# First turned probabilities copied earlier, second ones turned later, sparse scores behind the values of block 1

**Trace summary.** One profiled execution on the slowest core, in us unless ns is written; L12 is line 12 of the kernel. 1 busy time (PEld: TensorE's weight loads), 2 busy tenths in 40 slices (PEclk: granted clock), 3 DMA queues, 4 the chain that ended last, 5 costly groups with the idle time before them and its releaser, 6 DMA issues.

```text
span 307.1 us, 4357 instructions
## 1 busy us (share of the span) xinstructions
PE 291.0 (95%) x1528; PEld 243.9 (79%) x1528; DVE 233.8 (76%) x472; ACT 163.9 (53%) x284; POOL 70.6 (23%) x116
## 2 busy tenths in 40 slices
PE   7999999999999599899999999999999959999992
PEld 7799877888878478688888988778887748888892
DVE  4755789898989948875993786878897897689533
ACT  5978665555283829502675755473635754662101
POOL 6359400311306011001061740011330410110001
PEclk9999999999999989999999999999999997999998
DMA  7999949567829966995049796937677595767011
GB/s 251 372 363 393 384 152 362 189 122 220 240 103 203 276 188 189 236 260 176 1 134 376 235 351 171 389 116 194 218 144 254 81 345 131 267 103 170 2 68 68
DMA packets 87605, 65.25 MB, mean 213 GB/s; under 512 B 55584, under 2 KB 64544, under 8 KB 87584
## 3 DMA queue, kind: packets, MB, share of 16 engines
q1 hardware_dynamic: 87296, 64.72, 69.3%
q10 hardware_dynamic: 288, 0.26, 0.3%
HBM read 57.11 MB, written 7.86 MB: 212 GB/s over the span
## 4 chain that ended last, share of the span: by engine, by line
PE 78%; DVE 10%; ACT 4%; DMA 4%; issue 2%; SPq 1%; POOLq 0%; DVEq 0%; POOL 0%; ACTq 0%
PE bank_a L481 16%; PE bank_a L486 16%; PE bank_a L490 15%; PE bank_a L638 7%; PE bank_s L638 6%; PE bank_a L498 3%; PE bank_o L615 3%; ACT xt_pbuf L851 3%; DVE xt_pbuf L1157 2%; DMA pT<-turned 2%; DVE w_lo L1008 2%; DVE xt_pbuf L1173 1%; PE bank_t L460 1%; PE bank_s L579 1%; DMA w_raw<-in_w_in 1%
## 5 line engine op out<-in xcount | busy, mean ns | idle before, releaser
L1008 DVE TENSOR_TENSOR w_lo<-w_raw,w_hi 128x2048 fp32r<-128x2048 f32 (+1 forms) x46 | 99.2, 2163 | 17.9 <-ACT w_hi L780 17.7
L780 ACT ACTIVATE w_hi<-w_raw 128x2048 fp32r<-128x2048 f32 (+1 forms) x46 | 81.9, 1784 | 27.3 <-PE bank_a L490 18.3
L481 PE MATMUL bank_a<-w_hi,h_hi 128*128 128x512 f32 (+1 forms) x272 | 72.9, 390 | 0.0
L486 PE MATMUL bank_a<-w_hi,h_lo 128*128 128x512 f32 (+1 forms) x272 | 70.7, 382 | 0.0
L490 PE MATMUL bank_a<-w_lo,h_hi 128*128 128x512 f32 (+1 forms) x272 | 69.8, 378 | 0.0
L486 PEld LDWEIGHTS bank_a<-w_hi,h_lo 128*128 128x128 f32 x272 | 50.3, 190 | 9.9
L490 PEld LDWEIGHTS bank_a<-w_lo,h_hi 128*128 128x128 f32 x272 | 49.9, 188 | 9.5
L481 PEld LDWEIGHTS bank_a<-w_hi,h_hi 128*128 128x128 f32 x272 | 48.8, 190 | 10.8 <-issue 2.6
L1452 POOL TENSOR_TENSOR rt<-nat,tab 128x256 f32<-128x256 f32 x10 | 8.6, 862 | 103.7 <-ACT nat L835 103.6
L851 ACT ACTIVATE xt_pbuf<-xt_pbuf,st 128x128 f32<-128x128 f32 (+1 forms) x48 | 21.2, 442 | 19.1 <-DVE st L1157 19.1
L835 ACT ACTIVATE nat<-bank_a,st 128x512 f32<-128x512 f32 x20 | 13.6, 685 | 30.7 <-PE bank_a L490 30.7
(11 more groups left out here) (195 smaller groups left out, 428.1 us busy)
## 6 DMA issues: line engine op xcount, KB each, us to landing
w_raw<-in_w_in SPq DMA_DIRECT2D x30, 1024.0 KB, 6.8
w_raw<-in_w_out SPq DMA_DIRECT2D x8, 1024.0 KB, 8.3
w_raw<-in_w_in SPq DMA_DIRECT2D x8, 584.0 KB, 7.4
turned<-mixn SPq DMA_DIRECT2D x36, 128.0 KB, 2.7
prm<-in_rows SPq DMA_DIRECT2D x2, 705.0 KB, 7.8
w_raw<-in_w_in SPq DMA_DIRECT2D x2, 512.0 KB, 6.4
xres<-in_x SPq DMA_DIRECT2D x2, 512.0 KB, 9.4
dqT<-turned SPq DMA_DIRECT2D x2, 512.0 KB, 5.8
```

The costliest lines, as they stand in the source:

```text
L481: pe.matmul(bank, h_hi[:, HALF * half + kk, tok], whi[:, kk, :], start=half == 0 and kk == 0, stop=False)
L486: pe.matmul(bank, h_lo[:, HALF * half + kk, tok], whi[:, kk, :], start=False, stop=False)
L780: act.activation(unit(w_hi, u), unit(raw, u), ACT.Copy).then_inc(hi_done.sem, 1)
L1008: dve.tensor_tensor(unit(w_lo, u), unit(raw, u), unit(w_hi, u).bitcast(F32), ALU.subtract).then_inc(lo_done.sem, 1)
```

**Starting point.**

| what | before |
|---|---|
| median of 3 runs | 308.77 us (308.38 to 310.21) |
| the profiled execution's own time | 308.85 us |
| its span | 307.1 us |
| mean granted TensorE clock | 0.984 of full |
| TensorE busy | 291.0 us (95%) |
| VectorE busy | 233.8 us (76%) |
| ScalarE busy | 163.9 us (53%) |
| GpSimd busy | 70.6 us (23%) |
| share of TensorE in the chain that ended last | 78% |
| VectorE, DMA, ScalarE in that chain | 10%, 4%, 4% |

**Task.**

```python
def hybrid_layer(x, ...):
    h = rms_norm(x, pre_w)
    dq, dk, dv, dg, sq, sk, sv, sg, iq, ik, iw = split(h @ w_in)   # 4680 columns
    # rotary on dq, dk, sq, sk, iq, ik
    # A: differential attention, 4 heads, two 64-wide maps each, causal
    oa = (softmax(q1 k1) - lam * softmax(q2 k2)) @ dv
    oa = rms_norm(oa) * (1 - lambda_init) * silu(dg)
    # B: sparse attention, 4 heads of 128, the 64 best causal keys by an indexer
    score = sum_h relu(iq_h . ik) * iw_h ; keep = top_k(score, 64)
    ob = softmax(sq sk over keep) @ sv * silu(sg)
    return x + rms_norm(concat(oa, ob) @ w_out)
```

**Change tried.** On TensorE the wait for the third combining and the turn of those probabilities (`T_PD1B`) go from ahead of the values of block 0 to behind `second(17)`. The values of block 1 go from behind the sparse scores (12, 13, 14) to ahead of them. On VectorE the copy of `T_PD1A` and the transpose of the sparse keys go to directly behind the copy of `T_PD0`, ahead of the masks of scores 10 and 11. The two rounds of `choose` go behind those masks, the last single round behind `split_lo(18)`. The transpose of the first sparse probabilities (`turn_probs(PS0, 12)`) goes ahead of `gate_diff(0)`.

```diff
                 second(16)
                 first(17)
 
-                pe.wait_ge(combined.sem, combined.at(layer, 3))
-                turn_probs(T_PD1B, 10, 1, 2)
                 pe.wait_ge(t_drained.sem, t_drained.at(layer, T_PD0 + 1))
                 values(0, 0, v_diff, [[slot(0, h)] for h in range(HEADS)], place(layer, DV, 0) + 1)
                 second(17)
+
+                pe.wait_ge(combined.sem, combined.at(layer, 3))
+                turn_probs(T_PD1B, 10, 1, 2)
                 first(18)
+                pe.wait_ge(t_drained.sem, t_drained.at(layer, T_PD1B + 1))
+                values(1, 1, v_diff, [[slot(1 + h // 2, 2 * (h % 2) + t) for t in range(2)] for h in range(HEADS)],
+                       place(layer, DV, 1) + 1)
 
                 pe.wait_ge(sq_landed.sem, sq_landed.at(layer, sq_landed.per_layer))
                 pe.wait_ge(sk_landed.sem, sk_landed.at(layer, sk_landed.per_layer))
                 dsa_scores(12, 0, range(HEADS))
                 dsa_scores(13, 1, (0, 1))
                 dsa_scores(14, 1, (2, 3))
-                pe.wait_ge(t_drained.sem, t_drained.at(layer, T_PD1B + 1))
-                values(1, 1, v_diff, [[slot(1 + h // 2, 2 * (h % 2) + t) for t in range(2)] for h in range(HEADS)],
-                       place(layer, DV, 1) + 1)
                 second(18)
                 turn_mix(T_MD0, 0, 0)
                 first(19)
@@ -1289,25 +1290,25 @@
                 turn_squares(1, 4, sq_squares.sem)
                 combine(8, 1, 2, 0)
                 split_lo(layer, 17)
-                choose(1, 2)
                 drain(T_PD0, pT[:, 0, :])
+                drain(T_PD1A, pT[:, 1, :])
+                dve.wait_ge(sq_put.sem, sq_put.at(layer, 16 * SQUARES))
+                turn_squares(0, 5, sk_squares.sem)
                 mask_scores(10, 1, 2, causal[:, :])
                 mask_scores(11, 1, 2, causal[:, :])
-                dve.wait_ge(sq_put.sem, sq_put.at(layer, 16 * SQUARES))
-                turn_squares(0, 5, sk_squares.sem)
-                drain(T_PD1A, pT[:, 1, :])
-                choose(1, 1)
+                choose(1, 2)
                 combine(10, 1, 2, 2)
                 split_lo(layer, 18)
+                choose(1, 1)
                 mask_unchosen(1)
                 drain(T_PD1B, pT[:, 2, :])
                 split_lo(layer, 19)
                 mask_scores(12, 0, 4, work[0][:, :])
                 mask_scores(13, 1, 2, work[1][:, :])
                 mask_scores(14, 1, 2, work[1][:, :])
+                turn_probs(PS0, 12)
 
                 gate_diff(0)
-                turn_probs(PS0, 12)
                 split_lo(layer, 20)
                 turn_probs(PS1, 14)
                 dve.wait_ge(subln_ready.sem, subln_ready.at(layer, 1))
```

**Outcome.** Change in run time: +0.9%.

The changed kernel took 312.56 us (median of 20 runs, 309.58 to 313.99), the kernel before 309.91 us (20 runs, 307.00 to 311.71). The ratio is 1.009, with a 95% interval of 1.0063 to 1.0117: 2.65 us slower. Ratios in this document are of fast runs alone; one run of the study was slow, 310.74 us of the kernel with projection 16 moved early.

The account below looks back on a forecast made before the run. TensorE, busy 95% of the span, was taken to bound the kernel. From 308.8 us, 0.4 for the first layer and 0.1 for the second gave about 309.3; predicted were 309.2 us, range 307.2 to 310.8.

Parts of the forecast that it names:

- TensorE's pause stays: TensorE before the values of block 0: idle until about 104.5 instead of 104.9 us, 0.35 us won per layer.
- the scores come later: Sparse scores stand behind the values of block 1, 1.95 us; they and their masks end about 1.5 us later.
- what in the second layer reads the later scores: Second layer, transpose of the sparse probabilities: starts some 0.4 us later, slack near zero, 0.1 us put there.
- the first layer: TensorE already waits 1.3 us there for the sparse probabilities to land, so their 0.4 us delay reaches the end.
- The rival named: Projection 16 moved earlier than read: pause and slow clock go, 2 to 4 us per layer remain, about 303; faster by over 1%: 0.12.

**Why the prediction was wrong.**

Forecast were 309.2 us (307.2 to 310.8), 0.4 us more than the kernel before; measured were 312.56 against 309.91, 2.65 us more. That is outside the range, though 0.9% is still within the 1% that was given 0.80. The forecast started from 308.8 us, the median of three runs of the kernel before, where twenty runs gave 309.91. So of the 3.4 us by which it fell short 1.1 are in the starting time, and 2.2 in what the change does.

**The main cause.** The change puts the values of block 1, 1.78 us of matmuls, ahead of the sparse scores. With these values alone put back behind the scores and everything else of the change kept, the kernel took 308.84 us, 3.6 below the changed kernel's 312.42 in the same comparison; with only this move made in the kernel before, it took 314.78 against 309.60. The rest of the change takes back 2.4 of these 5.2 us.

**Right: TensorE's pause stays.** The prediction said that the 3.5 us wait for the combined probabilities goes and is replaced by a wait for ScalarE's move of projection 16, until about 104.5 us. The trace after has a wait of 3.25 us until 104.75, 0.09 us behind the end of that move, and one like it in the second layer. The pause ended 0.14 us sooner than in the kernel before, where 0.35 were forecast. With the move put ahead of ScalarE's exponentials the pause vanished and the kernel took 307.10 us.

**Right: the scores come later.** About 1.5 us were forecast; in the second layer the scores start 1.8 us later after the turn of its input (112.57 against 110.75 us). In the first layer they start 2.5 us later in one profile of the changed kernel and not later in two, by the clock behind the pause. The forecast's 1.95 us for the values is the length of a row whose end overlaps the next one; from their start to the next start it is 1.78.

**Wrong, the step that failed: what in the second layer reads the later scores.** The prediction followed one path from the scores, the turned sparse probabilities, on which the earlier transpose gives 1.04 us back, and put 0.1 us on the second layer. A second path leads from the scores over VectorE's masks, ScalarE's exponentials and squares and a step of GpSimd to the gating of block 1, and from there over two low parts and the gating of the sparse mix to the copies of the turned mix. The transpose and the gating of block 0 that were swapped do not stand on it: VectorE finishes both and is then idle for 0.96 us until GpSimd releases the gating of block 1 (0.94 in the kernel before), so the swap returns nothing there. With the swap undone and the rest of the change kept, the second layer had a new wait of 0.77 us for the turned sparse probabilities and still ended 45.1 us after its scores, as with it. In the kernel before the last of those copies ended 0.13 us before the product that reads it. The delay of 1.8 us therefore went through: the second layer took 157.68, 157.68 and 157.75 us in three profiles of the changed kernel, 155.94 in the kernel before. That is 1.75 us where 0.1 was forecast. TensorE's own work behind the scores did get 1.78 us shorter, and TensorE spent most of it on waits for VectorE. In all eight profiles of this study the end came 45.1 to 45.2 us after the second layer's scores.

**Wrong in size: the first layer.** The prediction had 0.4 us on the wait for the turned sparse probabilities and took the slow clock behind TensorE's pause as the same before and after. The wait did grow, from 1.3 us to 2.0, 2.2 and 2.3 us in three profiles. But the clock behind it is not fixed. In an execution of 314.06 us the granted clock was 0.50 (1.2 GHz) right behind the 3.27 us pause and it fell again behind the 2.27 us wait, where four matmuls took 2.05 us against 1.17; the first layer ended 3.4 us later than in the kernel before. In two executions of 309.6 and 309.8 us the clock was 1.00 (2.4 GHz) at both places and that layer ended 0.8 to 1.0 us sooner than in the kernel before, whose own clock had fallen behind its pause (0.66 over 105 to 110 us). With the move of the values alone made in the kernel before, the wait was 3.39 us and the slow stretch behind it cost 2.7. The median's 2.65 us less the second layer's 1.75 leaves about 0.9 us for the first layer, where 0.4 was forecast. This is an estimate that no single profile shows; the share of executions that lose their clock at each pause was not measured, so this part stays open.

That matmuls behind a wait run slow is what the Trainium skill has in "TensorE: Matmul & The Clock Gate", in the section "HAM oscillation — how this bites in real kernels": a wait for DMA lets the clock fall, and the work behind it starts cold. The traces agree for waits of 2.04, 2.27 and 3.39 us for the turned sparse probabilities (clock 0.50 behind them), and show that it does not follow each time: behind such waits of 1.98, 2.21 and 3.33 us the clock was 1.00.

**The rival named.** It wanted projection 16 moved early, and gave 303 us. Made in the changed kernel, that move gave 307.10: the pause went, but 1.7 and 2.0 us came back as waits before the sparse scores, and the first layer's wait for the sparse probabilities stayed at 2.0 us, with the clock at 0.50 behind it.

**What to carry to other kernels.**

Where work is moved ahead of a stage that feeds several engines, follow every path that leaves the stage, not only the one with a visible wait: read for each consumer how long before its use the input was ready. A gain from swapping two pieces counts only on the path that leaves from one of them. It is worth nothing on a path that passes both by: here VectorE waited 0.96 us for GpSimd behind both pieces, in either order. When a wait is lifted, look at the next instruction's own counters, and at where the engine that feeds them stands in its order: here 0.7 us of ScalarE's work, which started at 103.99 us and could start at 98.44, held TensorE for 3.25 us.

**What the hardware showed that was not expected.**

The same kernel on the same input keeps or loses TensorE's clock behind the same pause from one execution to the next. In the first layer of the changed kernel it was 1.00 behind pauses of 3.25 and 3.23 us and 0.50 behind one of 3.27. Behind its wait for the sparse probabilities it was 1.00 after 1.98 and 2.21 us and 0.50 after 2.27. Nor does the length order the cases over kernels: a wait of 2.04 us was followed by 0.50, one of 3.33 us by 1.00. In the second layer the clock fell to 0.50 behind the pause in all seven profiles that have it. Executions of the changed kernel ranged from 309.6 to 314.2 us with mean clocks from 0.993 to 0.972. A single profile of it, here that of the fastest of 20 runs, hid most of the loss.
